# A two-layer decoder trunk on one core: low parts moved between engines, the output product walked by token tile

## The diff under test

The low parts of input slot 3 and output slot 2 go from GpSimd to VectorE, in both layers. Input slot 2 of layer 0 is waited for piece by piece. In VectorE's order two conditioning sums stand earlier. The last two output slots are walked tile 0 first (slots 2, 3), then tile 1 (slots 2, 3), and squares, roots and normalisation of both norms follow tile by tile. In the expert loop the low part of entry 4 is made at the end of the expert before, the selection is made after entry 5, and ScalarE evaluates one Silu of one column at the head of each turn.

```diff
@@ -147,6 +147,11 @@
         q = j if 0 <= j < 8 else j - 4 if 12 <= j < 20 else -1
         return ((2 + q // QUARTERS, q % QUARTERS),) if q >= 0 else ()
 
+    def norm_place(n, t):
+
+        l, i = divmod(n, 5)
+        return TT * (5 * l + 2) + 2 * t + i - 2 if i in (2, 3) else TT * n + t
+
     def mixer_slots(l):
 
         if l > 0:
@@ -214,8 +219,9 @@
 
         if key[1] == "moe":
             return ("vector",)
-        return ("vector" if key[0] in ("gate", "up", "down") or key[0] == "out" and key[2] == 3 else "gpsimd",)
-    PIECEWISE = [("in", 0, 0), ("in", 0, 1)]
+        by_vector = key[0] in ("gate", "up", "down") or key[0] == "out" and key[2] > 1 or key[0] == "in" and key[2] == 3
+        return ("vector" if by_vector else "gpsimd",)
+    PIECEWISE = [("in", 0, 0), ("in", 0, 1), ("in", 0, 2)]
     LOWERS = ("vector", "gpsimd")
     LOWER_NO = {(w, key): sum(w in lower_by(k) for k in SPLITS[:n + 1]) for n, key in enumerate(SPLITS) for w in LOWERS}
     LOWER_PER = {w: sum(w in lower_by((kind, "moe", ch, h)) for kind, ch, h in ORDER) for w in LOWERS}
@@ -418,6 +424,7 @@
         ss = sb("ss", [P, DEPTH * 5, TT])
         var = sb("var", [P, DEPTH * 5, TT])
         minus_half = sb("minus_half", [P, TT])
+        silu_of_half = sb("silu_of_half", [P, 1])
         mask_ident, mask_before = sb("mask_ident", [P, P], F32R), sb("mask_before", [P, P], F32R)
         rstd = sb("rstd", [P, DEPTH * 5, TT])
         nmax = sb("nmax", [P, DEPTH, TT, HA])
@@ -810,16 +817,18 @@
 
             def lower_parts(keys):
                 for key in keys:
+                    if "gpsimd" not in lower_by(key):
+                        continue
                     if key[0] == "in" and key[2] == 1:
                         pool.wait_ge(hT_low, 8 * key[1] + 4)
                     lower_part(pool, "gpsimd", key)
 
             def inverse_root(n, t, tiles=1):
 
-                pool.wait_ge(ss_done, TT * n + t + tiles)
+                pool.wait_ge(ss_done, norm_place(n, t) + tiles)
                 v = var[:, n, t:t + tiles]
                 pool.tensor_scalar(v, ss[:, n, t:t + tiles], EPS, None, ALU.add).then_inc(var_done, tiles)
-                pool.wait_ge(var_done, TT * n + t + tiles)
+                pool.wait_ge(var_done, norm_place(n, t) + tiles)
                 pool.tensor_tensor(rstd[:, n, t:t + tiles], v, minus_half[:, 0:tiles], ALU.pow).then_inc(root_done, tiles)
 
             def load_quarters(keys):
@@ -845,8 +854,8 @@
                 clear_expert_sum(l)
                 if l == 0:
                     load_quarters(quarters[:2])
-                for n in (5 * l + 2, 5 * l + 3):
-                    for t in range(TT):
+                for t in range(TT):
+                    for n in (5 * l + 2, 5 * l + 3):
                         inverse_root(n, t)
                 if l == 0:
                     load_quarters(quarters[2:])
@@ -1323,18 +1332,19 @@
 
                 for b in range(4):
                     wait_free(pe, "y", l, b)
-                for j in range(4):
-                    wait_split(pe, ("out", l, j))
-                    pe.wait_ge(merged, 4 * l + j + 1)
+                for j, t in ((0, 0), (0, 1), (1, 0), (1, 1), (2, 0), (3, 0), (2, 1), (3, 1)):
+                    if t == 0:
+                        wait_split(pe, ("out", l, j))
+                        pe.wait_ge(merged, 4 * l + j + 1)
                     w = pair_tile(("out", l, j), D, 2)
-                    for b in range(4):
-                        t, half = b // 2, b % 2
+                    for half in range(2):
+                        b = 2 * t + half
                         for k in range(2):
                             last = mm3(ps[:, 4 + b, :], tokens(2 * j + k, slice(t * P, (t + 1) * P)),
                                        [x[:, k, half * 512:(half + 1) * 512] for x in w], j == 0 and k == 0, j == 3 and k == 1)
                         if j == 3:
                             last.then_inc(full[4 + b], 1)
-                    if j < 3:
+                    if j < 3 and t == 1:
                         last.then_inc(out_used, 1)
 
                 if l == 0:
@@ -1673,7 +1682,9 @@
                     gathered_raw(0, 0)
                     gathered_high(0)
                     wait_read(act, "count", 1)
+                    act.wait_ge(zeroed, 3)
                     with act.Fori(0, E) as e:
+                        act.activation(silu_of_half[:, :], minus_half[:, 0:1], ACT.Silu)
                         act.wait_ge(sel_turned, e + 1)
                         act.activation(selT[:, :], ps[:, 3, 0:T], ACT.Copy).then_inc(selT_ready, 1)
                         with act.If(has_few(act, e)):
@@ -1704,10 +1715,10 @@
                 dve.wait_ge(v_chain, chain[0])
 
             def wait_root(n, t):
-                dve.wait_ge(root_done, TT * n + t + 1)
-
-            def normalize_x(n):
-                for t in range(TT):
+                dve.wait_ge(root_done, norm_place(n, t) + 1)
+
+            def normalize_x(n, tiles=(0, 1)):
+                for t in tiles:
                     wait_root(n, t)
                     dve.tensor_scalar(xn[:, t, :], x[:, t, :], rstd[:, n, t:t + 1], None, ALU.mult).then_inc(xn_done, 1)
 
@@ -1929,7 +1940,7 @@
 
             def add_residual(n, t, halves, g):
 
-                dve.wait_ge(ss_done, TT * n + t + 1)
+                dve.wait_ge(ss_done, norm_place(n, t) + 1)
                 scaled_by_gain(t, halves, g)
                 add_scaled(n, t)
 
@@ -2093,17 +2104,18 @@
                 modulated_low(l, 0)
                 sum_beside(0)
                 sum_beside(1)
+                lower_part(dve, "vector", ("in", l, 3))
+                sum_beside(2)
                 dve.wait_ge(tables, 1)
                 for t in range(TT):
                     wait_read(dve, "in", l, 1, t)
                 link(rope(heads_view(C_QA, HA), HA))
-                sum_beside(2)
+                sum_beside(3)
                 for t in range(TT):
                     wait_read(dve, "in", l, 3, t)
                 link(rope(natP[:, :, C_KR:C_KR + ROPE].unsqueeze(2), 1))
                 dve.tensor_copy(kn[:, :, 0:ROPE], natP[:, :, C_KR:C_KR + ROPE])
                 dve.tensor_copy(kn[:, :, HEAD:HEAD + ROPE], natP[:, :, C_KR:C_KR + ROPE]).then_inc(q_ready, 1)
-                sum_beside(3)
                 link(rope(heads_view(C_QI, HI + 1), HI + 1))
                 dve.tensor_copy(ki[:, :, 0:HEAD], natP[:, :, C_KI:C_KI + HEAD])
                 dve.tensor_copy(ki[:, :, HEAD:P], natP[:, :, C_KI:C_KI + HEAD]).then_inc(qi_ready, 1)
@@ -2149,11 +2161,12 @@
                         if j == SOFTMAX[t]:
                             softmax(l, t)
                 merge(l)
+                lower_part(dve, "vector", ("out", l, 2))
                 lower_part(dve, "vector", ("out", l, 3))
                 lower_part(dve, "vector", ("gate", 0 if l == 0 else "moe", 0, 0))
                 for t in range(TT):
                     add_residual(5 * l + 2, t, [(ps[:, 4 + 2 * t + h, :], (free[4 + 2 * t + h], ORD[("y", l, 2 * t + h)] + 1)) for h in range(2)], GTG[(l, 2)])
-                normalize_x(5 * l + 3)
+                    normalize_x(5 * l + 3, (t,))
                 modulated("hT", l, 1)
                 dve.wait_ge(acc0, l + 1)
                 if l == 0:
@@ -2205,14 +2218,14 @@
                     gathered_low(0)
                     low_moe(2, 0)
                     low_moe(3, 0)
+                    low_moe(4, 0)
                     with dve.Fori(0, E) as e:
                         un = (e, DENSE_UNITS)
 
                         dve.wait_ge(sel_turned, e + 1)
-                        select(e + 1)
                         with dve.If(has_few(dve, e)):
-                            low_moe(4, e)
                             low_moe(5, e)
+                            select(e + 1)
                             hidden(un, 0, few=True)
                             low_moe(6, e)
                             low_moe(7, e)
@@ -2262,7 +2275,7 @@
                             low_next(e, 0, 1)
                             gathered_low(e + 1)
                             stand_in(dve, [(few_yg, 2)])
-                        low_next(e, 2, 3)
+                        low_next(e, 2, 3, 4)
                         for b in range(4):
                             dve.wait_ge(full[4 + b], e + MOE_FIRST[4 + b] + 1)
                             add_unit(b, e)
```

## What the kernel has to compute

```python
for layer in range(DEPTH):
    mod = silu(c) @ w_ada[layer] + b_ada[layer]
    sh1, sc1, gt1, sh2, sc2, gt2 = split(mod, 6)
    h = rmsnorm(x, norm_gains[layer, 0]) * (1.0 + sc1) + sh1
    proj = h @ w_in[layer]                       # queries, latent, indexer, pool, stick, gates
    merged = g_a * (y_a @ w_br_a) + g_b * (y_b @ w_br_b) + g_c * (y_c @ w_br_c)
    y = merged @ w_out[layer]
    x = x + gt1 * rmsnorm(y, norm_gains[layer, 1])
    h = rmsnorm(x, norm_gains[layer, 2]) * (1.0 + sc2) + sh2
    y = swiglu(h, ...) if layer == 0 else moe_swiglu(h, ...)
    x = x + gt2 * rmsnorm(y, norm_gains[layer, 3])
```

## The kernel as it stood

| | |
|---|---|
| time, median of 3 | 1192.85 us |
| profiled execution, time / span | 1188.94 us / 1186.6 us |
| mean granted TensorE clock | 0.955 |
| PE (matmul) busy | 1090.4 us, 92% |
| DVE busy | 822.5 us, 69% |
| ACT busy | 665.7 us, 56% |
| POOL busy | 337.6 us, 28% |
| chain that ended last | PE 70%, DVE 11%, POOL 6%, ACT 4%, issue 4%, DMA 3% |

### Its profile

How to read it: one execution, slowest core, us unless ns; L and a number is a source line. 1 busy time by engine, 2 the same in 40 slices (tenths; PEclk the granted TensorE clock), 3 DMA queues, 4 the chain that set the end, 5 groups by cost and what they waited for, 6 DMA issues and landing times.

```text
span 1186.6 us, 17585 instructions
## 1 busy us (share of the span) xinstructions
PE 1090.4 (92%) x6742; PEld 966.0 (81%) x6743; DVE 822.5 (69%) x849; ACT 665.7 (56%) x706; POOL 337.6 (28%) x285
## 2 busy tenths in 40 slices
PE   2698999889999998999997699799999999999996
PEld 2478889779988996899996578699787878787885
DVE  6685886868777867346337577545678797979796
ACT  2415666454333345357663557444578777868774
POOL 1669587821000103984768100000000000000000
PEclk8799999989999998999999779899999999999998
DMA  9967586349887986563435248555589898989892
GB/s 337 365 223 243 188 282 251 110 175 336 286 312 259 348 285 213 163 204 108 142 125 177 71 156 290 185 177 189 204 304 357 285 356 284 348 310 324 318 322 89
DMA packets 138426, 287.81 MB, mean 243 GB/s; under 512 B 10084, under 2 KB 61436, under 8 KB 138108
## 3 DMA queue, kind: packets, MB, share of 16 engines
q1 hardware_dynamic: 128444, 260.43, 63.6%
q0 software_dynamic: 6832, 26.22, 6.2%
q10 hardware_dynamic: 3088, 0.28, 0.2%
HBM read 285.86 MB, written 1.05 MB: 242 GB/s over the span
## 4 chain that ended last, share of the span: by engine, by line
PE 70%; DVE 11%; POOL 6%; ACT 4%; issue 4%; DMA 3%; DVEq 1%; SPq 0%; ACTq 0%; POOLq 0%
PE ps L861 68%; POOL wl L641 6%; DVE acc L1750 4%; ACT wh L1432 2%; DVE wl L641 2%; DVE big L2040 1%; DMA ring<-in_w_in 1%; DMA ring<-in_w_gate_dense 1%; DMA ring<-in_w_br_b 1%; PE ps L1167 1%; PE ps L919 1%; DVE big L1910 1%; DMA ring<-in_w_ada 0%; DVE x L1926 0%; DMA bias<-in_b_ada 0%
## 5 line engine op out<-in xcount | busy, mean ns | idle before, releaser
L1432 ACT ACTIVATE wh<-ring 128x2048 fp32r<-128x2048 f32 (+2 forms) x144 | 261.1, 1825 | 175.1 <-DMA ring<-in_w_in 39.6
L641 POOL TENSOR_TENSOR wl<-ring,wh 128x512 fp32r<-128x512 f32 (+2 forms) x208 | 281.4, 1388 | 129.7 <-ACT wh L1432 122.6
L861 PE MATMUL ps<-hTh,wl 128*128 128x256 f32 x976 | 272.5, 279 | 0.0
L641 DVE TENSOR_TENSOR wl<-ring,wh 128x2048 fp32r<-128x2048 f32 (+1 forms) x92 | 200.7, 2207 | 55.5 <-ACT wh L1432 55.3
L861 PE MATMUL ps<-hTh,wh 128*128 128x256 f32 x760 | 214.6, 282 | 3.7 <-DVE hTl L1730 1.9
L641 DVE TENSOR_TENSOR wl<-ring,whx 128x2048 fp32r<-128x2048 f32 (+2 forms) x90 | 182.6, 2048 | 48.1 <-ACT whx L1432 47.8
L861 PE MATMUL ps<-hTl,wh 128*128 128x256 f32 x760 | 212.0, 279 | 0.0
L1432 ACT ACTIVATE whx<-ring 128x2048 fp32r<-128x2048 f32 (+2 forms) x92 | 157.8, 1725 | 66.0 <-DMA ring<-in_w_gate_dense 32.3
L861 PEld LDWEIGHTS ps<-hTh,wl 128*128 128x128 f32 x976 | 185.5, 190 | 0.0
L821 POOL TENSOR_SCALAR var<-ss 128x1 f32<-128x1 f32 (+1 forms) x17 | 4.6, 273 | 549.2 <-ACT xn L1399 548.9
L861 PEld LDWEIGHTS ps<-hTh,wh 128*128 128x128 f32 x760 | 144.2, 190 | 7.1 <-issue 4.6
(11 more groups left out here) (262 smaller groups left out, 2078.4 us busy)
## 6 DMA issues: line engine op xcount, KB each, us to landing
ring<-in_w_down_moe SPq DMA_DIRECT2D x40, 1024.0 KB, 5.0
ring<-in_w_in SPq DMA_DIRECT2D x36, 1024.0 KB, 5.9
ring<-in_w_gate_moe SPq DMA_DIRECT2D x32, 1024.0 KB, 7.3
ring<-in_w_up_moe SPq DMA_DIRECT2D x32, 1024.0 KB, 6.4
ring<-in_w_ada SPq DMA_DIRECT2D x24, 1024.0 KB, 7.4
ring<-in_w_ada POOLq DMA_DIRECT2D x24, 1024.0 KB, 7.2
ring<-in_w_gate_moe SPq DMA_DIRECT2D x16, 768.0 KB, 4.5
ring<-in_w_up_moe SPq DMA_DIRECT2D x16, 768.0 KB, 4.4
```

The source lines that it names most:

```text
L641: last = eng.tensor_tensor(low_of(key)[:, c], ring[:, slot(key), c], high_of(key)[:, c].bitcast(F32), ALU.subtract)
L861: return pe.matmul(o, a, b, start=start, stop=stop, **kw)
L1432: act.activation(high_of(key), ring[:, slot(key), 0:width(key)], ACT.Copy).then_inc(high, 1)
```

## Expected

TensorE was taken to bound nearly the whole span, with gains only where it waits for a low part or a norm. The terms -6 - 2.5 - 2 - 3.5 - 1 gave -15 us: 1178 us, range 1169 to 1187.

## Timing with the edit

New time over old: 0.9958, so close to no change.

The changed kernel takes 1188.47 us (median of 20 runs, 1182.79 to 1194.64) where the kernel before takes 1194.01 us (20 runs, 1190.41 to 1197.43): 0.9958 of the time, 95% interval 0.9944 to 0.9973. That is 5.5 us less, where 15 us less were forecast (1178 us, range 1169 to 1187). The two profiled executions, 1188.40 us after and 1188.94 us before, don't show the difference: the one of before was faster than all 20 timed runs of its kernel.

What follows compares the result with a forecast made beforehand.

Steps and rivals of the forecast that it cites:

- The step that failed: Norms behind both layers' output: tile 0's hide under products, only tile 1's chain remains, ending 1 us sooner per layer: -2 us.
- Output slot 2 on VectorE: Both layers' output: VectorE makes the low part before TensorE needs it, removing waits and slow matmuls: -6 and -2.5 us.
- Input slots, piecewise waiting and earlier conditioning sums: Layer 0's input: these edits take perhaps half of TensorE's 7.7 us of waits for GpSimd's low parts: -3.5 us.
- Expert loop: Experts: entry 4's earlier low part ends some of 1.7 us of waits, entry 5 can cost part again: -1 us.
- The strongest way to the other side: Experts' entry 5 and selection over 1 us late, conditioning sums delayed, clock falling in remaining waits: kernel ends near 1199 us.

## Looking back

### Why the prediction was wrong

**Outcome.** The change was forecast to save 15 us (1178 us) and saved 5.5 (1188.5 us). The sign was right, the size was not. The main cause is the new order of the norms, tile by tile: with it, and the walk of the output products, put back and all else kept, the kernel takes 1180.6 us, which is 11 us less than the kernel before on the same chip (ratio 0.9907 against the changed kernel's 0.9958; their intervals don't meet). So the new order of the norms and the walk cost some 6 us by the ratios, 8 by the medians, and took back more than half of what the rest of the change brought. The second cause, a weight copy that the walk holds up, hides behind the first. Taking away the walk alone (1189.9 us) or the copy alone (1188.7) gains nothing, putting back the norms alone gains about half (1184.3), and the norms with either of the two gains all of it (1180.6 and 1180.8).

**The step that failed: tile 0 is finished about 2.7 us before tile 1, its norms hide under products, and each layer's chain ends 1 us sooner (-2 us in all). In its place the runs show a loss of 6 to 8 us.** Tile 0 was done sooner in both layers, by more than was said: the old walk already had it 2.75 us ahead of tile 1, the new one has it 5.5 us ahead. But the traces show each engine's instructions starting in the order in which they stand, and two of them stood badly.
- *Norms tile by tile.* Tile 1's first sum of squares stands on ScalarE behind tile 0's second one, which waits 4.0 us for VectorE's residual. In layer 0 it started 5.3 us after tile 1's products; with the old order and the old walk it starts as they end. The order was compared in three pairs: 1188.5 against 1184.3 us with the tile walk, 1189.9 against 1180.6 with the slot walk, and, with the first gate copy moved as well (to places that differ a little), 1188.7 against 1180.8. By medians or ratios it costs 3 to 9 us in every pair; the intervals of the first pair overlap, those of the other two don't meet. In the last two pairs the price lies in layer 0's norms (2.3 to 2.8 us), in the dense stage behind them (2.4 to 4.2) and in layer 1's norms (2.5 to 2.8). In the first, the changed kernel's own, it lies in the dense stage alone (213.8 and 212.5 us against 206.6): in layer 0 the copy told of next sets the time with either order (39.6 and 39.8 us from the output to the dense stage), and in layer 1 nothing stood ahead of tile 1. This is the main cause.
- *Tile walk.* Output slot 2 is used up half a slot later. ScalarE's copy of the first gate weights waits for it, and tile 0's squares stand behind the copy. So tile 0's PSUM banks, in which its products lie, are freed late, TensorE's conditioning product waits 2.25 us for them, and then runs at the lower of the clock's two levels (the 22 us around it have a granted clock of 0.68, against 0.90 before). With the old norms the traces have 39.8 us from layer 0's first output product to the first dense product, against 34.0 with the walk put back too; the kernels' times differ by 3.6 us (1184.3 against 1180.6), or 2.6 by the ratios, whose intervals overlap. With the copy moved between the two tiles' sums the wait is gone, the clock there is 0.84, the stretch takes 33.6 us and the kernel 1180.8. The prediction looked at when data is ready and never at what stands ahead of it in ScalarE's list, though the diff left the gate copy in its place.

The Trainium skill, in "PSUM — Partial Sum Buffer", section "Engine vs sequencer instructions", says that the queues of ScalarE, VectorE and GpSimd are "strict FIFO". The traces agree: the squares at 242.40 us, whose data was there near 237.7, start only as the copy ahead of them ends.

**Also wrong in that step: that tile 1's chain had anything to gain.** In layer 1, from tile 1's first sum, which starts as its products end, to its transposes it took 6.95 us before (661.80 to 668.75) and 7.09 after (662.98 to 670.07). In the old order it already ran without an obstacle. The wait ahead of the transposes, 4.91 us, became two of 1.54 and 4.56, and from the first output product to the first routing product layer 1 took 32.9 us, where the old order and walk have 32.7 with slot 2 moved alone.

**Output slot 2 on VectorE: forecast -8.5 us (6 in layer 1, 2.5 in layer 0); measured -8.0.** With that alone on the kernel before: 1183.3 us, 0.9933 (0.9904 to 0.9962). Layer 1's output to the routing took 32.7 us instead of 39.9, layer 0's to the dense stage 33.4 instead of 36.4. That is 10.2 us in the traces, of which 2.3 go again right behind: the routing products took 9.5 us in that trace, where the kernel before has 7.2. The reading of the wait and of the slow matmuls behind it held.

**Input slots, piecewise waiting and earlier conditioning sums: forecast -3.5 us; about -2.** The kernel with the order put back is at 0.9907 of before; slot 2 alone is 0.9933 and the expert loop alone 0.9993, which leaves 0.2%, 2.3 us, with an uncertainty larger than itself. The traces have layer 0's first output product at 220.3 to 222.1 us in the kernels with these edits, and at 223.5 to 224.1 us in those without: 1.4 to 3.8 us. The step took layer 1 for nothing, and there the edits seem to cost something: from its first transpose to its first output product the seven traces with them have 166.2 to 167.4 us, the three without 164.7 to 165.5. Right in kind for layer 0, and perhaps a third too large in all.

**Expert loop: forecast -1 us; measured -0.8** (0.9993, 0.9970 to 1.0015), which can't be told from nothing. The table loads of the experts went from two to one each (16 to 8, of 1.28 us) and that bought nothing to see, as ScalarE isn't what TensorE waits for there. The Trainium skill, in "ScalarE: Activation LUTs", section "What ACT_TABLE_LOAD costs", gives about 1283 ns for one; the 1.28 us of the rows agrees.

**The strongest way to the other side** named entry 5's low part, the delayed conditioning sums and the clock. The clock was indeed part of the loss, but behind layer 0's output, where no wait was foreseen. Without the failed step the forecast would have been -13 us; the kernel with norms and walk put back measured -11.1. Slot 2 (-8.0) and the expert loop (-0.8) were measured alone, and the inputs' -2.3 is what is left. The norm order and the walk then took back 6 of it.

**What stays open.** Why the dense stage is longer behind the new norms is only half answered. It took 213.8 and 212.5 us in two traces of the changed kernel and 212.5 with the slot walk, against 206.5 to 208.4 in the four kernels with the old norms and slot 2 on VectorE, and 208.9 with the new norms and the gate copy moved. Most of this is the clock. Over the whole stage it was granted at 0.96 to 0.97 in those three traces and at 0.99 to 1.00 in the four; the lower level (0.50) held for 15.9, 11.1 and 14.5 us of it in the three and for 0 to 6.0 us in the four. Half of that, 5.5 to 7.9 us against 0 to 3.0, is my estimate of what it cost. In the changed kernel the lower level lasted from 248.1 to 265.2 us, 5.3 us into the stage. With the tile walk and the old norms it lasted from 246.2 to 259.9 and was over when the stage began at 261.0. In the changed kernel it came again at 292.5 for 6.8 us, behind a wait of 1.92 us for a conditioning sum; in the second trace that wait was 1.21 us and the clock held, but it fell at 454.9, behind a wait of 1.82 us for a low part. Why such waits and falls follow from the order of the norms wasn't isolated. Two kernels with output slot 2 still on GpSimd and the old norms, 207.1 and 210.5 us, show that single traces of this stage differ by 3 us with no change in it.

### What to carry to other kernels

Before an engine's result is moved earlier, write down the list of the engine that reads it: here the gain ended at the first instruction ahead of that reader which waited for something else, a slot's release (the gate copy, 240.58 us) as well as data (tile 0's second sum, 247.50 us). Two short chains that share engines did better here with like steps side by side (both first sums, then both second sums) than one chain behind the other, by 3 to 9 us. And look for a second obstacle behind the first: here taking away one of two gained nothing or half, and taking away both gained all. Last, a change of several parts is tried part by part: the single move of one low part was worth 8.0 us, and all the parts together 5.0.

### What the runs showed of the hardware that was not expected

A GpSimd low part of one slot takes 5.0 us in stretches of layer 1 where VectorE has little to do and 6.8 to 10.0 us at layer 1's output, beside VectorE's own work; VectorE's takes 2.29 us alone and 3.4 beside GpSimd. So a slot taken from GpSimd costs VectorE little: with it gone, VectorE made output slots 2 and 3 of layer 0 in 4.48 us together, where slot 3 alone had taken 3.38.

The fall of the granted clock cost more than the wait ahead of it. In layer 0 of the kernel with the tile walk and the old norms a wait of 2.24 us was followed by the conditioning product at the lower level all through: its last pair started 8.1 us after its first (246.37 to 254.42), where the kernel with the walk put back too took 4.3 us (244.86 to 249.15).

The routing products vary in the same way with no change of order: from the first routing product to the counting product it took 7.2 us before, 7.3 with norms and walk put back, and 9.5 both in the changed kernel and in the one with only slot 2 moved.
